# A trunk of two layers on one core: values computed transposed, stacked weights in the compression products, and several reorderings

## The diff under test

The two value projections are computed transposed (weights stationary, 256 tokens moving), copied to a tile `vT`, and turned back by four transposes. In the compression, the high and low halves of the inputs lie beside each other in one tile of 62 columns, so that one product with `whi` replaces two; its lower rows are added by VectorE. In the recurrent block, ScalarE copies two blocks of `xr` before the split of a weight chunk, no longer after it. In the routing, the first expert chunk is split within the norm, the ranks of both halves of the tokens are worked out in one go, slots and the selection matrix come ahead of the combination weights, two splits come later, TensorE gets five filler matmuls, and its read of the number of extra passes moves behind the loop of experts. In the tail, transposes move ahead of the last projection product. The new semaphores are left out below.

```diff
@@ -173,6 +173,9 @@
         vcb = sb("vcb", [P, G, 4 * DH], where=at)
+        early = ExitStack()
+        vT = sb("vT", [P, 2, S], where=early)
+        early.close()
         q0 = sb("q0", [P, KD, S], F32R, where=at)
@@ -183,8 +186,8 @@
         mf = sb("mf", [P, 2, CS, G, NC], where=kv)
-        mh = sb("mh", [P, 2, CS, G * NC], F32R, where=kv)
-        ml = sb("ml", [P, 2, CS, G * NC], F32R, where=kv)
+        mhl = sb("mhl", [P, 2, CS, 32 + G * NC], F32R, where=kv)
+        mh, ml = mhl[:, :, :, 0:G * NC], mhl[:, :, :, 32:32 + G * NC]
         hid = sb("hid", [P, 2, 2, G * NC], where=kv)
@@ -554,6 +560,8 @@
             nc.gpsimd.memset(vcb[:, :, :], 0.0).then_inc(vcb_zero, 1)
+            pool.wait_ge(cb_ps, 2)
+            nc.gpsimd.memset(mhl[:, :, :, G * NC:32].bitcast(F32), 0.0).then_inc(vcb_zero, 1)
@@ -655,6 +663,8 @@
                 root(k, 1)
+                if n == N_FFN1:
+                    hi_to(C_MOE + 1)
                 for h in range(2):
@@ -709,9 +719,9 @@
             for m in range(6):
-                hi_to(C_IN + m // 2 + 4)
                 xr(m)
-            hi_to(6)
+                if m % 2:
+                    hi_to(C_IN + m // 2 + 4)
             gates_of(0)
@@ -803,7 +813,7 @@
             act.wait_ge(mf_done, 1)
-            nc.scalar.activation(mh[:, :, :, :], mf[:, :, :, :, :].rearrange("p a l g c -> p a l (g c)"), ACT.Copy)\
+            nc.scalar.activation(mh, mf[:, :, :, :, :].rearrange("p a l g c -> p a l (g c)"), ACT.Copy)\
                 .then_inc(mh_done, 1)
@@ -811,7 +821,7 @@
                                          ACT.Copy).then_inc(kdh_done, 1)
-            nc.scalar.activation(vn[:, 0, :], ps[:, 3, 0:S], ACT.Copy).then_inc(kd_done, 1)
+            nc.scalar.activation(vT[:, 0, :], ps[:, 3, 0:S], ACT.Copy).then_inc(kd_done, 1)
             hi_to(C_W1 + 2)
@@ -820,8 +830,8 @@
             def units(w):
-                act.wait_ge(pe_used, C_W1 + 2 * w + 2)
-                nc.scalar.activation(hidr[:, w, :], ps[0:G * NC, w, 0:HID], ACT.Gelu_apprx_tanh)\
+                act.wait_ge(unit_sum, w + 1)
+                nc.scalar.activation(hidr[:, w, :], hidr[:, w, :], ACT.Gelu_apprx_tanh)\
                     .then_inc(hidr_done, 1)
@@ -899,11 +909,11 @@
             warm(ACT.Exp)
-            act.wait_ge(lg_done, 1)
-            nc.scalar.activation(rt[:, 0, :, :], rt[:, 0, :, :], ACT.Exp).then_inc(lge_done, 1)
             act.wait_ge(pT_ps, 2)
...
                 .then_inc(pTh_done, 1)
+            act.wait_ge(lg_done, 1)
+            nc.scalar.activation(rt[:, 0, :, :], rt[:, 0, :, :], ACT.Exp).then_inc(lge_done, 1)
             hi_to(C_MOE + 3)
@@ -1067,6 +1077,8 @@
                 rows_of(n, 1, xn_done)
+                if n == N_FFN1:
+                    lo_to(C_MOE + 1)
                 for h in range(2):
@@ -1254,8 +1266,8 @@
             dve.wait_ge(mh_done, 1)
-            v.tensor_tensor(ml[:, :, :, :], mf[:, :, :, :, :].rearrange("p a l g c -> p a l (g c)"),
-                            mh[:, :, :, :].bitcast(F32), ALU.subtract).then_inc(ml_done, 1)
+            v.tensor_tensor(ml, mf[:, :, :, :, :].rearrange("p a l g c -> p a l (g c)"),
+                            mh.bitcast(F32), ALU.subtract).then_inc(ml_done, 1)
             lo_to(C_W1 + 1)
@@ -1270,10 +1282,20 @@
             dve.wait_ge(pe_used, C_KV + 3)
-            v.tensor_copy(vn[:, 1, :], ps[:, 7, 0:S]).then_inc(kd_done, 1)
+            v.tensor_copy(vT[:, 1, :], ps[:, 7, 0:S]).then_inc(kd_done, 1)
+            def add_parts(w):
+                dve.wait_ge(pe_used, C_W1 + 2 * w + 2)
+                link(v.tensor_copy(hidr[:, w, :], ps[32:32 + G * NC, w, 0:HID]))
+                v.tensor_tensor(hidr[:, w, :], ps[0:G * NC, w, 0:HID], hidr[:, w, :], ALU.add).then_inc(unit_sum, 1)
             lo_to(C_W1 + 4)
+            dve.wait_ge(vn_ps, 1)
+            v.tensor_copy(vn[:, :, :], ps[:, 3, :].rearrange("p (r n) -> p r n", r=2)).then_inc(vn_done, 1)
+            add_parts(0)
             for t, h in quarters:
                 xT_lo(N_MIX1, t, h)
+            add_parts(1)
@@ -1424,28 +1446,39 @@
             block_norm(H_WO, C_WO + 3, N_FFN1, 5)
-            lo_to(C_MOE + 1)
             dve.wait_ge(pe_used, C_RT + 1)
             v.tensor_copy(lgT[:, :], ps[0:E, 0, 0:S]).then_inc(lgT_done, 1)
-            lo_to(C_MOE + 2)
             dve.wait_ge(lg_ps, 1)
+            rank = rt[:, 1, :, :]
+            li = lg[:, :, :].unsqueeze(2).broadcast_to([P, TB, E, E])
+            lj = lg[:, :, :].unsqueeze(3).broadcast_to([P, TB, E, E])
+            earlier = lower8.unsqueeze(1).broadcast_to([P, TB, E, E])
+            link(v.tensor_tensor(cmpa[:, :, :, :], li, lj, ALU.is_gt))
+            link(v.tensor_tensor(cmpb[:, :, :, :], li, lj, ALU.is_equal))
+            link(v.tensor_tensor(cmpb[:, :, :, :], cmpb[:, :, :, :], earlier, ALU.mult))
+            link(v.tensor_tensor(cmpa[:, :, :, :], cmpa[:, :, :, :], cmpb[:, :, :, :], ALU.add))
+            link(v.tensor_reduce(rank, cmpa[:, :, :, :], AX.X, ALU.add))
+            v.tensor_scalar(sel[:, :, :], rank, 2.0, None, ALU.is_lt).then_inc(sel_done, 1)
             link(v.tensor_reduce(top, lg[:, :, :], AX.X, ALU.max))
-            rank = rt[:, 1, :, :]
+            p_lo(2, 2)
+            dve.wait_ge(sel_done, 1)
+            dve.wait_ge(cnt_ps, 1)
+            slot = rt[:, 3, :, :]
+            link(v.scalar_tensor_tensor(slot, ps[:, 1, 0:TB * E].rearrange("p (t e) -> p t e", t=TB), 1.0,
+                                        sel[:, :, :], ALU.add, ALU.mult))
+            link(v.tensor_scalar(slot, slot, -1.0, None, ALU.add))
+            link(v.tensor_copy(posit[:, :, 1:1 + E], slot))
             for t in range(TB):
-                li = lg[:, t, :].unsqueeze(1).broadcast_to([P, E, E])
-                lj = lg[:, t, :].unsqueeze(2).broadcast_to([P, E, E])
-                link(v.tensor_tensor(cmpa[:, t, :, :], li, lj, ALU.is_gt))
-                link(v.tensor_tensor(cmpb[:, t, :, :], li, lj, ALU.is_equal))
-                link(v.tensor_tensor(cmpb[:, t, :, :], cmpb[:, t, :, :], lower8, ALU.mult))
-                link(v.tensor_tensor(cmpa[:, t, :, :], cmpa[:, t, :, :], cmpb[:, t, :, :], ALU.add))
-            link(v.tensor_reduce(rank, cmpa[:, :, :, :], AX.X, ALU.add))
-            v.tensor_scalar(sel[:, :, :], rank, 2.0, None, ALU.is_lt).then_inc(sel_done, 1)
-            dve.wait_ge(sel_done, 1)
+                last = v.tensor_scalar(Pm[:, t, :], iota, posit[:, t, 1:2], None, ALU.is_equal)
+            last.then_inc(p_ready, 1)
@@ -1454,19 +1487,6 @@
-            dve.wait_ge(cnt_ps, 1)
-            slot = rt[:, 3, :, :]
-            link(v.scalar_tensor_tensor(slot, ps[:, 1, 0:TB * E].rearrange("p (t e) -> p t e", t=TB), 1.0,
-                                        sel[:, :, :], ALU.add, ALU.mult))
-            link(v.tensor_scalar(slot, slot, -1.0, None, ALU.add))
-            link(v.tensor_copy(posit[:, :, 1:1 + E], slot))
-            for t in range(TB):
-                last = v.tensor_scalar(Pm[:, t, :], iota, posit[:, t, 1:2], None, ALU.is_equal)
-            last.then_inc(p_ready, 1)
-            lo_to(C_MOE + 3)
-            p_lo(2, 2)
@@ -1495,15 +1515,17 @@
             link(v.tensor_scalar(over_p, over_p, -float(P), None, ALU.add))
-            dve.wait_ge(xeh_done, 1)
-            tokens_lo(0)
             link(v.tensor_tensor(part, by_item(comb), by_token(pick), ALU.mult))
...
             v.tensor_copy(metai[:, :], meta[:, :]).then_inc(meta_done, 1)
+            dve.wait_ge(xeh_done, 1)
+            tokens_lo(0)
+            lo_to(C_MOE + 2)
             dve.wait_ge(xeh_done, 2)
             tokens_lo(1, 6)
+            lo_to(C_MOE + 3)
@@ -1830,36 +1852,32 @@
-            def value_rows(n, bank):
-                wh, wl = chunk_view(whi, n, KD), chunk_view(wlo, n, KD)
-                for t in range(TB):
-                    for k in range(KD):
-                        ts = slice(P * t, P * t + P)
-                        last = mm3(ps[:, bank, P * t:P * t + P], xTh[:, k, ts], xTl[:, k, ts],
-                                   wh[:, k, P:2 * P], wl[:, k, P:2 * P], k == 0, k == KD - 1)
-                return last
...
             pe.wait_ge(setup_ev, 2)
-            value_rows(C_KV + 1, 3).then_inc(pe_used, 1)
+            transposed_product(C_KV + 1, 1, ps[:, 3, 0:S]).then_inc(pe_used, 1)
             pe.wait_ge(lo_done, C_KV + 3)
             transposed_product(C_KV + 2, 0, ps[:, 6, 0:S])
-            value_rows(C_KV + 2, 7).then_inc(pe_used, 1)
+            transposed_product(C_KV + 2, 1, ps[:, 7, 0:S]).then_inc(pe_used, 1)
...
             pe.wait_ge(ml_done, 1)
+            pe.wait_ge(vcb_zero, 2)
...
                     for l in range(8):
-                        last = mm3(ps[0:G * NC, w, 0:HID], mh[:, w, 8 * part + l, :], ml[:, w, 8 * part + l, :],
-                                   wh[:, l, :], wl[:, l, :], part == 0 and l == 0, part == 1 and l == 7)
+                        row = mhl[:, w, 8 * part + l, :]
```

(34 more changed lines are left out.)

## The computation

```python
def recurrent_block(xn, w_in, conv_w, conv_b, w_a, b_a, w_x, b_x, lam, w_out):
    gate, xr = jnp.split(xn @ w_in, 2, axis=-1)
    xr = causal_dwconv(xr, conv_w, conv_b)
    h = rg_lru(xr, w_a, b_a, w_x, b_x, lam)
    return (jax.nn.gelu(gate) * h) @ w_out

def nsa_shared_kv(x, ...):
    kv = (rmsnorm(x, kv_norm) @ w_kv).reshape(B, S, 6, 2, 64)
    k_ct, v_ct, k_slc, v_slc, k_win, v_win = [kv[:, :, j] for j in range(6)]
    def compress(t, pos_emb, w1, w2):
        blk = t[:, idx] + pos_emb[:, None, :]
        ...
        return jax.nn.gelu(blk @ w1) @ w2
    ...

def moe_ffn(x, w_router, w_gu, w_down):
    logits = x @ w_router
    top_val, top_idx = lax.top_k(logits, 2)
    top_w = jax.nn.softmax(top_val, axis=-1)
    ...
    for e in range(8):
        y = y + combine[..., e:e + 1] * swiglu(x, w_gu[e], w_down[e])
```

## The kernel as it stood

| what | value |
|---|---|
| median of 3 runs | 1566.09 us (1564.33 to 1566.91) |
| the profiled execution's own time | 1563.67 us |
| span of the profile | 1561.8 us |
| TensorE matmul busy | 1520.7 us, 97% of the span |
| VectorE busy | 1242.7 us, 80% |
| ScalarE busy | 1028.9 us, 66% |
| mean DMA rate | 287 GB/s |
| TensorE on the chain that ended last | 87% |

### One profiled run, no edit

How to read it: one execution, slowest core, us unless ns; L and a number is a source line. 1 busy time by engine, 2 the same in 40 slices (tenths; PEclk the granted TensorE clock), 3 DMA queues, 4 the chain that set the end, 5 groups by cost and what they waited for, 6 DMA issues and landing times.

```text
span 1561.8 us, 21524 instructions
## 1 busy us (share of the span) xinstructions
PE 1520.7 (97%) x8019; PEld 1286.1 (82%) x8019; DVE 1242.7 (80%) x1132; ACT 1028.9 (66%) x972; POOL 27.9 (2%) x39
## 2 busy tenths in 40 slices
PE   7999999999999799999999999999999999999997
PEld 6989999989888688888888888888888888888886
DVE  6874545577795788988898898898898898889885
ACT  5844434366583567777777777777787777777774
POOL 1000000010001000000000000000000000000000
PEclk9999999999999899999999999999999999999999
DMA  9559955547212599999999999999999999999970
GB/s 300 202 138 214 306 181 179 184 147 254 96 55 92 200 348 379 347 349 380 350 352 372 353 354 375 356 349 368 367 343 363 367 352 352 375 347 350 380 277 28
DMA packets 209375, 448.24 MB, mean 287 GB/s; under 512 B 9307, under 2 KB 53691, under 8 KB 209324
## 3 DMA queue, kind: packets, MB, share of 16 engines
q1 hardware_dynamic: 204780, 431.41, 77.8%
q0 software_dynamic: 4112, 15.34, 4.2%
q10 hardware_dynamic: 432, 0.79, 0.2%
HBM read 442.26 MB, written 5.24 MB: 287 GB/s over the span
## 4 chain that ended last, share of the span: by engine, by line
PE 87%; DVE 5%; DMA 4%; ACT 3%; issue 1%; SPq 1%; DVEq 0%; ACTq 0%
PE ps L1599 23%; PE ps L1601 23%; PE ps L1600 23%; PE ps L1628 3%; PE ps L1630 3%; PE ps L1629 3%; DMA raw<-in_ffn_w_gu_dram 2%; PE ps L2101 2%; DVE wlo L989 1%; DMA raw<-in_rg_w_in_dram 1%; ACT whi L594 1%; PE ps L1987 1%; PE ps L1617 1%; PE ps L2074 1%; PE ps L2073 1%
## 5 line engine op out<-in xcount | busy, mean ns | idle before, releaser
L989 DVE TENSOR_TENSOR wlo<-raw,whi 128x2048 fp32r<-128x2048 f32 x408 | 929.7, 2282 | 238.7 <-ACT whi L594 236.6
L594 ACT ACTIVATE whi<-raw 128x2048 fp32r<-128x2048 f32 x408 | 778.2, 1909 | 358.3 <-PE ps L1601 255.1
L1599 PE MATMUL ps<-whi,xeh 128*128 128x512 f32 x896 | 359.4, 401 | 1.6 <-DVE xel L1471 1.6
L1601 PE MATMUL ps<-whi,xel 128*128 128x512 f32 x896 | 354.6, 396 | 0.0
L1600 PE MATMUL ps<-wlo,xeh 128*128 128x512 f32 x896 | 354.2, 395 | 0.0
L1601 PEld LDWEIGHTS ps<-whi,xel 128*128 128x128 f32 x896 | 168.8, 188 | 40.5
L1599 PEld LDWEIGHTS ps<-whi,xeh 128*128 128x128 f32 x896 | 168.8, 188 | 39.2 <-issue 1.8
L1600 PEld LDWEIGHTS ps<-wlo,xeh 128*128 128x128 f32 x896 | 168.9, 188 | 37.8
L1599 PE MATMUL ps<-whi,hth 128*128 128x512 f32 x448 | 178.7, 399 | 0.0
L1628 PE MATMUL ps<-xTh,whi 128*128 128x256 f32 x608 | 173.7, 286 | 4.6 <-ACT xrp L683 2.7
L1601 PE MATMUL ps<-whi,htl 128*128 128x512 f32 x448 | 177.3, 396 | 0.0
(11 more groups left out here) (305 smaller groups left out, 1475.0 us busy)
## 6 DMA issues: line engine op xcount, KB each, us to landing
raw<-in_moe_w_gu_dram SPq DMA_DIRECT2D x224, 1024.0 KB, 5.2
raw<-in_moe_w_down_dram SPq DMA_DIRECT2D x112, 1024.0 KB, 5.2
raw<-in_ffn_w_gu_dram SPq DMA_DIRECT2D x24, 1024.0 KB, 5.9
raw<-in_ffn_w_down_dram SPq DMA_DIRECT2D x12, 1024.0 KB, 5.8
raw<-in_rg_w_in_dram SPq DMA_DIRECT2D x8, 1024.0 KB, 13.3
raw<-in_ple_w_gate_dram SPq DMA_DIRECT2D x8, 1024.0 KB, 5.0
raw<-in_rg_w_out_dram SPq DMA_DIRECT2D x4, 1024.0 KB, 12.7
raw<-in_nsa_w_q_dram SPq DMA_DIRECT2D x4, 1024.0 KB, 6.4
```

Source lines behind the costliest of these rows:

```text
L594: nc.scalar.activation(whi[:, n % SPL, 0:width], raw[:, n % RAW, 0:width], ACT.Copy)\
L989: v.tensor_tensor(wlo[:, n % SPL, 0:width], raw[:, n % RAW, 0:width], whi[:, n % SPL, 0:width].bitcast(F32), ALU.subtract).then_inc(lo_don ...
L1599: mm(to, sh, mh_, start=start, stop=False)
L1601: return mm(to, sl, mh_, start=False, stop=stop)
```

## On the chip

About level: a run takes 0.39% less time than it did.

| | before | after |
|---|---|---|
| median | 1566.09 us (7 runs, 1564.33 to 1567.61) | 1560.07 us (7 runs, 1558.94 to 1561.59) |
| ratio after to before | | 0.9961, 95% interval 0.9952 to 0.9971 |
| span of the profiled execution | 1561.8 us | 1557.1 us |
| TensorE matmul busy | 1520.7 us | 1517.1 us |
| VectorE busy | 1242.7 us | 1244.2 us |

The account below looks back on a forecast made before the run. TensorE was taken to bound most of the span, waiting for VectorE at three changed places; 1.5 + 5 + 1 + 0.5 - 0.5 = 7.5 us off 1566.1 gave 1558.5 us, between 1553.5 and 1563.5.

Parts of the forecast that it names:

- Routing: From the router's logits to the expert products: a shorter chain there saves 5 us, which the expert loop behind it keeps.
- Logits sooner: In the routing: with the first split inside the norm and the second behind the gather, logits come about 2 us sooner.
- Joint ranks: In the routing: working out the ranks of both token halves in one go saves about 1 us.
- The start on half of the gathered tokens: At the first expert products: starting on the first half of the tokens, with slots ahead of the weights, saves 2 us.
- slots ahead of the weights: In the routing: slots before the combination weights, together with starting on the first half of the tokens, save 2 us.
- Values and compression: Value projections and compression ahead of the gate product: 8.7 us of TensorE saved, VectorE becomes the limit, 1.5 us counted.
- strongest way to a slower end: TensorE, waiting in the compression, gets a lower clock; query products at half pace lose some 10 us: 1569 us; slower 0.04.
- Tail: After the expert loop: a product placed in TensorE's 1.65 us wait for the transposed low halves saves about 1 us.
- Late register read: TensorE's read of the number of extra passes, moved behind the expert loop, costs 0.5 us.
- Recurrent copies: In the recurrent block: ScalarE's copies ahead of the weight split save 0.5 us.

## Afterwards

### Why the prediction was partly right

The main cause of the measured gain is the reordered routing. With the routing alone put back, the changed kernel took 1566.9 us instead of 1560.07, as long as the kernel before (ratio 1.0008, 0.9998 to 1.0017). The time and the direction came out as forecast, 1560.07 us for 1558.5, but the values' term of the sum came to nothing, one of the routing's mechanisms was another than named, and other terms were mis-sized.

- **Routing, forecast 5 us, measured 6.8 us (7.1 us against the kernel before of each group).** Logits sooner, because no split stands in front of them, had been put at 2 us and brought 2.4 in the trace. Joint ranks, with the maximum moved behind them, brought 1.0 us for 1. Two more mechanisms had been put at 2 us together. The start on half of the gathered tokens is the term mis-sized: from the gather to the first expert product the trace gains 2.8 us. Of these 1.7 stay in a trace with the new routing whose gather is as slow as before, and 1.1 go with a faster gather (5.47 us for 6.45). The other, slots ahead of the weights, had the wrong mechanism: VectorE had finished the weights and stood waiting 1.44 us for TensorE's counting matmuls, so their order held nothing up. The 1.0 us gained there came from the counting, whose granted clock was 1.00 instead of 0.50. The wait in front of it had shrunk from 4.30 to 0.84 us; three fillers and the shorter work on VectorE both did that, and no run parted them. That the loop of experts keeps the lead held: from its first product to the tail it took the same time in both traces but for 1.1 us, most of it the register read.
- **Values and compression, forecast a gain of 1.5 us, measured none.** This is the step that failed. Alone on the kernel before, the part took 1566.21 us against 1566.13 (ratio 1.0003, 0.9994 to 1.0012). Undone in the changed kernel, it left 1561.51 us, too near 1560.07 for the runs to tell. The saved matmuls were there: the compression began 4.9 us sooner, and its first half was 1.7 us shorter. That VectorE would become the limit was said, and the chain shows it holding the stretch from 369.8 to 384.3 us. What the sum had wrong is that something would be left over. VectorE was 2.1 us ahead, then spent 3.6 us on the new copy, two pairs of sums and a wait for ScalarE that the sums brought, and split the gate weights some 1.5 us later than before. TensorE had only 1.4 us of slack there, and its gate product started 0.2 us later. On top, TensorE's waits of 2.8 and 3.4 us ended with the granted clock at 0.50 in the gate product, 2.6 us in that trace. This was the strongest way to a slower end that the prediction named, there priced at some 10 us on the query products; it came at a quarter of the price, and nearly all of it on the gate product ahead of them. That the attention began 2.8 us later in the trace is no measure of the part, as the profile of before is from an execution 2.4 us below its kernel's median.
- **Tail, forecast 1 us.** The wait for the low halves fell by 1.3 us, but from the end of the expert loop to the end of the kernel the traces gain only 0.4 us (41.9 us before, 41.6 after). In the kernel with the register read put back, TensorE came to the tail 0.9 us sooner, and its gated products still started at the same 1525.59 us: it waited for VectorE's norm and low halves instead. The tail was not tried by itself.
- **Late register read, forecast to cost 0.5 us.** It takes 0.9 us on TensorE and costs nothing that the runs can tell: with the read put back ahead of the loop the kernel took 1559.72 us (ratio 0.9960, 0.9946 to 0.9974), and the gated products of the tail started at that same time.
- **Recurrent copies, forecast 0.5 us.** The dense layer's first product came 0.9 us sooner in the one profile, but at 104.88 us, sooner still, in a kernel without this part of the change, where the kernel before had 106.04; and the first key product came at the same 350.51 us. Nothing of it reached the key products, and it was not tried by itself.

That the sum of 7.5 us came near the measured 6.0 is in part luck: the routing's surplus, some of it from a clock that the prediction had no term for there, stood in for the values' missing gain.

The page "TensorE: Matmul & The Clock Gate" of the Trainium skill, section "What's actually happening", states that the gate's default is the low rate and that activity releases it. The traces agree: with fillers in the waits the gate product's clock was 1.00, without them 0.50. The same section of that page of the Trainium skill states, for the start of a kernel, that the number of slow matmuls differs between runs of one kernel. The key products here, in the middle of the kernel, agree: their clock from 350 to 354 us was 0.94 to 1.00 in five traces and 0.50 in three, with the same code in that stage.

### What to carry to other kernels

Matmuls saved on TensorE are worth only what the engine that prepares its next operands leaves over; count that engine's instructions in order up to the next operand, with the new ones among them, before counting the matmuls. Where TensorE waits on a chain of small VectorE instructions, as in this routing, moving large independent work out of the chain and starting on the first half paid in full here, since a stage bound by TensorE follows. Look at TensorE's own small matmuls inside such a chain too: here the counting, at full clock, took 1.0 us less. Differences of two or three microseconds between two profiles can be the clock of one execution; a part run alone, timed many times, tells.

### What the runs showed of the hardware

A wait of TensorE of 3.4 to 4.4 us ahead of the gate product was followed by a granted clock of about 0.50 for some 5 us in four traces (the changed kernel, the same with the routing or the register read put back, and the kernel with the values and the compression alone). After a wait of 4.30 us in the old routing the counting ran at 0.50, and after one of 0.84 us in the new one at 1.00. After a wait of 2.8 us the clock fell in one trace (0.80 and 0.77 in the next stretches of 4 us) and stayed at 1.00 in three others. The low clock moves between places from execution to execution of much the same code: the key products ran at 0.50 until 356 us in one profile and at 1.00 from 351 us in another. A filler matmul of 128x128 floats is two records of 0.115 us on TensorE, so one costs 0.23 us.
